# V of three head pairs in the first weight pass, and a pair's sums and weighted V behind the second block of scores of the next pair

## The edit

The columns of V are divided among the groups in another way: `V_WIDTHS` = (384, 384, 256) instead of four times 256. The first pass computes V of three pairs with the gates, 400 columns; one group of 384 columns (three pairs) stands behind the iteration p = 2; the group of the iteration p = 4 is gone; the last one keeps its 256. The weights of the 384-column group are three units of 128 columns by 1024 channels in three neighbouring slots, and its moving operand has three pieces of 128 columns, one out of each slot; it waits for the low parts of all three before its first matmul. The ring has five slots, the first two units have places of their own, and units 2 to 6 are loaded when the first pass is done. The sums of a pair go to bank 7, and `sums(p-1)` and `weighted_values(p-1)` are issued inside `scores(p)`, directly behind its second half. DVE takes the reciprocal before the maximum.

```diff
-VQ = 256
-VG = VQ + HEADS
+V_WIDTHS = (384, 384, 256)
+V_FIRST = (0, 3, 6)
+V_BEHIND = 2
+VG = V_WIDTHS[0] + HEADS
-RING_A, RING_B = 4, 16
+RING_A, RING_B = 5, 16
...
-        if p in (2, 4):
-            order += [("v", p // 2, 0), ("v", p // 2, 1)]
-    order += [("v", 3, 0), ("v", 3, 1)]
+        if p == V_BEHIND:
+            order += [("v", 1, i) for i in range(3)]
+    order += [("v", 2, 0), ("v", 2, 1)]
...
-        PV_BANKS, SUM_BANKS = [6] * (PAIRS - 1) + [4], [6] * (PAIRS - 1) + [5]
+        PV_BANKS, SUM_BANKS = [6] * (PAIRS - 1) + [4], [K1_BANK] * (PAIRS - 2) + [6, 5]
...
-                    if u >= RING_A:
+                    if u >= RING_A + 2:
                         sp.wait_ge(*used(u - RING_A))
...
             for p in range(2, PAIRS):
-                maximum(p)
-
                 if p < PAIRS - 1:
                     inverse_sums(p - 1)
+                maximum(p)
+
+                if p < PAIRS - 1:
                     q_scaled(p + 1)
                     shifted(p, 0)
                     shifted(p, 1)
-                    split_until(U["k", p + 1] + 3)
+                    split_until(U["k", p + 1] + (4 if p == V_BEHIND else 3))
...
+                if proj_bank(n) == K1_BANK and proj[n][1] > 1:
+                    pe.wait_ge(inv_done, proj[n][1] - 1)
...
+                if q == 1:
+
+                    dst = dst.rearrange("p (s n) -> p s n", s=3)
+                    slots = parts_a[:, 0:3 * 2048].rearrange("p (s n) -> p s n", s=3)
+                    lo, hi = slots[:, :, k * P:(k + 1) * P], slots[:, :, 1024 + k * P:1024 + (k + 1) * P]
+                    if t == 0 and k == 0:
+                        pe.wait_ge(w_lo, U["v", 1, 2] + 1)
...
                     if p < PAIRS - 1:
+                        if c and p:
+                            sums(p - 1)
+                            weighted_values(p - 1)
                         for k in range(4 * c, 4 * c + 4):
                             key_step(p + 1, 0, k)
...
                 scores(p)
                 if p < PAIRS - 1:
-                    if p:
-                        sums(p - 1)
                     queries(p + 1)
                     keys(p + 1, 1)
-                    if p:
-                        weighted_values(p - 1)
-                    if p in (2, 4):
+                    if p == V_BEHIND:
                         for t in range(NT):
-                            values(p // 2, t)
+                            values(1, t)
```

More of the change, by code:

```diff
@@ L169, in build @@
         VK = 80 * KB
-        v_sb = at("values", [P, NT * VQ], F32, VK)
+        v_sb = [at(f"values{g}", [P, NT * n], F32, VK + off) for g, (n, off) in enumerate(zip(V_WIDTHS, (0, 20 * KB, 0)))]
         k_sb = at("keys", [P, T], F32, VK + 16 * KB)
@@ L180, in build @@
         logit = [at(f"logit{i}", [P, NT * Q2], F32, LP + 9216 * i) for i in range(2)]
-        max_tmp = [at(f"max_tmp{i}", [P, NT * Q2 // 2], F32, LP + 18432 + 9216 * i) for i in range(2)]
+        max_tmp = [at(f"max_tmp{i}", [P, NT * Q2 // 2], F32, LP + 18432 + 4608 * i) for i in range(2)]
         OT = 180 * KB
@@ L249, in build @@
         vg_hi_done, vg_lo_done = sem("w_vg_hi"), sem("w_vg_lo")
+        w_in_first = [sem(f"w_in_first{i}") for i in range(2)]
         w_in_a = [sem(f"w_in_a{i}") for i in range(RING_A)]
@@ L290, in build @@
             proj += [("k", p + 1, 0), ("q", p + 1), ("k", p + 1, 1)]
-            if p in (2, 4):
-                proj += [("v", p // 2, t) for t in range(NT)]
-        proj += [("v", 3, t) for t in range(NT)]
+            if p == V_BEHIND:
+                proj += [("v", 1, t) for t in range(NT)]
+        proj += [("v", 2, t) for t in range(NT)]
         PROJ = {name: n for n, name in enumerate(proj)}
@@ L527, in v_part @@
                     act.wait_ge(gate_step, 1 if t >= 4 else 2)
[L528 to L530 removed]
+                elif q == 2 and t == 0:
+                    act.wait_ge(pv_full, V_FIRST[1])
+                w = V_WIDTHS[q]
+                act.activation(v_sb[q][:, t * w:(t + 1) * w], bank(proj_bank(n), w), ACT.Copy,
                                scale=rstd_col[:, t:t + 1]).then_inc(v_done, 1)
@@ L1084, in value_step @@
                 n = PROJ["v", q, t]
-                dst = bank(proj_bank(n), VQ)
-                u = U["v", q, k // 4]
-                _, lo, hi = slot_of(u)
-                c = slice(k % 4 * VQ, (k % 4 + 1) * VQ)
+                dst = bank(proj_bank(n), V_WIDTHS[q])
                 if k == 0:
                     bank_free(n)
-                if t == 0 and k % 4 == 0:
-                    pe.wait_ge(w_lo, SPLITS[u])
-                pe.matmul(dst, xg_hi_t(k, t * P, P), hi[:, c], start=(k == 0), stop=False)
-                pe.matmul(dst, xg_lo_t(k, t * P, P), hi[:, c], start=False, stop=False)
-                mm = pe.matmul(dst, xg_hi_t(k, t * P, P), lo[:, c], start=False, stop=(k == KD - 1))
+                if q == 1:
[4 more added lines that the diff above has]
+                        pe.wait_ge(w_lo, U["v", 1, 2] + 1)
+                else:
+                    u = U["v", 2, k // 4]
+                    c = slice(k % 4 * V_WIDTHS[2], (k % 4 + 1) * V_WIDTHS[2])
+                    lo, hi = (w[:, c] for w in slot_of(u)[1:])
+                    if t == 0 and k % 4 == 0:
+                        pe.wait_ge(w_lo, u + 1)
+                pe.matmul(dst, xg_hi_t(k, t * P, P), hi, start=(k == 0), stop=False)
+                pe.matmul(dst, xg_lo_t(k, t * P, P), hi, start=False, stop=False)
+                mm = pe.matmul(dst, xg_hi_t(k, t * P, P), lo, start=False, stop=(k == KD - 1))
                 if k == KD - 1:
@@ L1184, in weighted_values @@
                 out_v = bank(PV_BANKS[p], QN)
+                g = max(i for i, first in enumerate(V_FIRST) if first <= p)
                 for t in range(NT):
-                    pe.wait_ge(v_done, NT * (p // 2) + t + 1 if p > 1 else NT)
+                    pe.wait_ge(v_done, NT * g + t + 1 if g else NT)
                     if t % 4 == 0:
@@ L1269, in _ @@
                     for t in range(2, NT):
-                        values(3, t)
+                        values(2, t)
                     weighted_values(p - 1)
@@ L1512, in weight_units @@
     cut = {
-        "v": lambda q, half: tiles(w_qkv[half * HALF:(half + 1) * HALF], 2 * D + q * VQ, VQ),
+        "v": lambda g, i: (tiles(w_qkv, 2 * D + V_FIRST[1] * P + i * P, P) if g == 1 else
+                           tiles(w_qkv[i * HALF:(i + 1) * HALF], 2 * D + V_FIRST[2] * P, V_WIDTHS[2])),
         "k": lambda p: tiles(w_qkv, D + p * P, P),
```

74 lines of the change are left out of this document (41 added, 33 removed).

## The program it belongs to

```python
q, k, v = jnp.split(h @ w_qkv, 3, axis=-1)
log_f = jax.nn.log_sigmoid((h @ w_f + b_f).astype(jnp.float32))
cum = jnp.cumsum(log_f, axis=1)
logits = jnp.einsum('bqhd,bkhd->bhqk', q_i, k) * scale
logits = logits + (c_i.transpose(0, 2, 1)[..., :, None] - cum_t[..., None, :])
p = jax.nn.softmax(jnp.where(mask, logits, NEG_INF), axis=-1)
o = jnp.einsum('bhqk,bkhd->bqhd', p.astype(v.dtype), v)
x = x + o.reshape(B, S, D) @ w_o
```

## Where the time went without the edit

| | us |
|---|---|
| median of 3 runs | 511.44 |
| range of the runs | 511.38 to 511.73 |
| the profiled execution | 512.72 |
| its slowest core (core 1), first to last instruction | 510.9 |
| the other cores | 508.5 to 510.7 |
| PE busy on core 1 | 499.7 |

### Profiler output for the unedited kernel

How to read it: one execution, slowest core, us unless ns; L and a number is a source line. 1 busy time by engine, 2 the same in 40 slices (tenths; PEclk the granted TensorE clock), 3 DMA queues, 4 the chain that set the end, 5 groups by cost and what they waited for, 6 DMA issues and landing times.

```text
span 510.9 us, 8378 instructions; the slowest of 8 cores (508.5 to 510.9 us)
## 1 busy us (share of the span) xinstructions
PE 499.7 (98%) x3540; PEld 449.3 (88%) x3540; DVE 247.6 (48%) x350; ACT 246.7 (48%) x432; POOL 19.3 (4%) x30
## 2 busy tenths in 40 slices
PE   7999999999999999999999999999999999999994
PEld 4998878899888998789999999999999888888883
DVE  2964468531368115575211212110125777898873
ACT  5946874622755236755112000100015689998751
POOL 0000000000000000000000300000000000000000
PEclk9989999999999999999999999999999999999998
DMA  7912412110222012131199999989997499999941
GB/s 191 314 53 83 147 65 83 42 42 0 84 83 81 4 49 75 43 124 42 12 301 329 338 333 317 336 264 301 274 274 220 115 329 336 320 335 337 321 171 41
DMA packets 27428, 92.10 MB, mean 180 GB/s; under 512 B 3584, under 2 KB 5120, under 8 KB 27392
## 3 DMA queue, kind: packets, MB, share of 16 engines
q1 hardware_dynamic: 27104, 91.42, 55.8%
q10 hardware_dynamic: 288, 0.16, 0.1%
HBM read 91.04 MB, written 0.52 MB: 179 GB/s over the span
## 4 chain that ended last, share of the span: by engine, by line
PE 91%; DVE 3%; DMA 2%; ACT 2%; issue 1%; SPq 1%; ACTq 0%
PE acc L1373 12%; PE acc L1309 12%; PE acc L1113 6%; PE acc L1114 6%; PE acc L1115 6%; PE acc L1093 5%; PE acc L1094 5%; PE acc L1095 5%; PE acc L1170 3%; PE acc L1192 3%; PE acc L1284 3%; PE acc L1404 3%; PE acc L1439 3%; PE acc L1437 3%; PE acc L1438 3%; PE acc L1406 3%
## 5 line engine op out<-in xcount | busy, mean ns | idle before, releaser
L767 DVE TENSOR_TENSOR w_lob<-w_rawb,w_hib 128x1024 fp32r<-128x1024 f32 x66 | 76.8, 1220 | 6.3 <-ACT w_hib L516 5.9
L516 ACT ACTIVATE w_hib<-w_rawb 128x1024 fp32r<-128x1024 f32 x66 | 65.1, 1048 | 3.8 <-DMA w_rawb<-in_weights 3.6
L1309 PE MATMUL acc<-mlp_in,w_rawb 128*128 128x144 f32 x512 | 63.0, 286 | 0.0
L1373 PE MATMUL acc<-hidden,w_rawb 128*128 128x144 f32 x512 | 63.0, 286 | 0.0
L1373 PEld LDWEIGHTS acc<-hidden,w_rawb 128*128 128x128 f32 x512 | 62.8, 190 | 0.0
L1309 PEld LDWEIGHTS acc<-mlp_in,w_rawb 128*128 128x128 f32 x512 | 62.9, 190 | 0.0
L589 ACT ACTIVATE logit<-acc,neg_decay_cols,key_scale 128x144 f32<-128x144 f32 x128 | 48.2, 486 | 17.3 <-PE acc L1170 17.2
L1093 PE MATMUL acc<-w_hia,x_gain_parts 128*128 128x256 f32 x192 | 54.8, 286 | 0.0
L1094 PE MATMUL acc<-w_hia,x_gain_parts 128*128 128x256 f32 x192 | 54.3, 283 | 0.0
L1095 PE MATMUL acc<-w_loa,x_gain_parts 128*128 128x256 f32 x192 | 54.3, 283 | 0.0
L1113 PE MATMUL acc<-x_gain_parts,w_hia 128*128 128x512 f32 x128 | 51.6, 403 | 0.0
(11 more groups left out here) (184 smaller groups left out, 878.5 us busy)
## 6 DMA issues: line engine op xcount, KB each, us to landing
w_rawb<-in_weights SPq DMA_DIRECT2D x138, 512.0 KB, 9.1
w_rawa<-in_weights SPq DMA_DIRECT2D x21, 512.0 KB, 3.5
x_stage<-in_x_t SPq DMA_DIRECT2D x7, 512.0 KB, 11.2
w_vg_raw<-in_w_vg SPq DMA_DIRECT2D x7, 136.0 KB, 10.6
residual<-in_x_own SPq DMA_DIRECT2D x1, 576.0 KB, 6.3
w_rawq<-in_weights SPq DMA_DIRECT2D x1, 512.0 KB, 3.8
gain_row<-in_gain_out SPq DMA_DIRECT2D x1, 512.0 KB, 10.0
out<-y_nat SPq DMA_DIRECT2D x2, 256.0 KB, 2.3
```

The costliest lines, as they stand in the source:

```text
L516: act.activation(hi[:, :], raw[:, :], ACT.Copy).then_inc(w_hi, 1)
L767: dve.tensor_tensor(lo[:, :], raw[:, :], hi[:, :].bitcast(F32), ALU.subtract).then_inc(w_lo, 1)
L1309: mm = pe.matmul(bank(2 * (i % 3) + half, QN), slot_of(u)[0][:, k * P:(k + 1) * P], h_t[:, k * QN:(k + 1) * QN], start=(k == 0), stop=(k = ...
L1373: mm = pe.matmul(bank(DN0_BANKS[j % 2], QN), slot_of(u)[0][:, kk * P:(kk + 1) * P], hid[:, k * QN:(k + 1) * QN], start=(k == 0), stop=(k = ...
```

## On the chip

Run time stayed within half a per cent, down by 0.47%.

| | before | after |
|---|---|---|
| median of 5 runs, us | 511.44 | 509.07 |
| range of the runs | 511.37 to 511.73 | 508.96 to 509.37 |
| ratio, 95% interval | | 0.9953, 0.9939 to 0.9968 |
| the profiled execution | 512.72 | 508.96 |
| span of its slowest core | 510.9 (core 1) | 507.2 (core 3) |

The kernel is 2.4 us faster where 3.9 were forecast. The new median, 509.07, lies inside the range of 505.0 to 510.4, and the whole interval is beyond the 0.2% that can be told from nothing; the size was missed by 1.5 us. The two profiled executions differ by 3.8 us, but the one before lies 1.3 above its median and the one after is the fastest of five; the medians are what counts.

The account below looks back on a forecast made before the run. PE was taken as the bound, 91% of the chain. First pass +9.3, wider group -13.0, moved sums and weighted V -1.9, late queries +1.7 gave -3.9 us: 511.44 to 507.5, range 505.0 to 510.4.

Parts of the forecast that it names:

- Two groups of 256 become one of 384, -13.0: Groups of V in attention: 46.4 us goes and 33.4 comes, shorter by 13.0 us.
- rival 3: Groups of V: fixed cost not saved per matmul, 10.2 us won instead of 13.0, total 510.3; chance 0.07.
- Sums and weighted V behind the scores, -1.9: Attention iterations: cheaper edges inside float32 work, shorter by 1.9 us, bounds 0 and 2.7.
- Rival 4: Attention: scores do not join with the sums, 0 instead of 1.9 won, 509.4; chance 0.14.
- The wait of 1.7: Ahead of the 384-column group: late queries make PE wait for three low parts, longer by 1.7 us, once.
- Rival 2: Behind the wait ahead of the 384-column group: idle PE brings the clock down, +1.5 us, 509.0; chance 0.17.
- rival 1: 384-column group: jumps between its three pieces are slow, at 46 ns each 525.2 us; chance 0.06.
- First pass, the 168 matmuls, +9.0: Blocks 1 to 7: 168 matmuls at 0.180 instead of 0.1266 us, longer by 9.0 us.
- First pass, the fall of the clock, kept: Behind the one-column matmuls: a clock fall of the same length, some 1.5 us, costs the same again.
- rival 5: First pass: slowest core has no fall of the clock, 1.5 us more go, 506.0; chance 0.14.
- Block 0 mostly waits for data ... I put this at +0.5: First pass, start of block 1: wider low weight part and 200 KB DMA add 0.5 us, between nothing and 1.
- no other wait of PE above 1 us: Sign of being right: before the output product, PE waits above 1 us only ahead of the 384-column group.

Follow-up runs that it names:

- e1: Changed kernel with only the new widths of V; sums, weighted V, reciprocal and bank of the sums in their old places; 510.2 us, ratio 0.9969.
- e2: Kernel before with only the move of sums, weighted V and reciprocal, widths of V as before; 508.7 to 510.2 us, ratio 0.9954.
- e3: Changed kernel with two of the three low parts made on DVE before the queries are scaled; 507.7 us, ratio 0.9922.
- e7: Changed kernel with the 384-column group's moving operand read in one piece instead of three, so another V is computed; one execution, 509.09 us.
- e4: Changed kernel with three instead of two matmuls on zeros ahead of the first matmul of V; 507.9 us, ratio 0.9926.
- e10: Changed kernel with two low parts early on DVE and a third matmul on zeros; 506.37, 506.39 and 507.45 us, ratio 0.9886.
- e8: Kernel before with one instead of two matmuls on zeros ahead of block 0; one execution, 511.57 us.

## Afterwards

### Why the prediction was right or wrong

- **Two groups of 256 become one of 384, -13.0.** Right. 33.49 us against 33.4, and 12.9 less by `e1`. The pace read between the rows of 256 and 512 columns, 13 to 14 ns above the columns, held for 384 (0.1734 us, 13 ns above). So rival 3 fell: the fixed cost is saved with each matmul. By the formula of the Trainium skill, "TensorE: Matmul & The Clock Gate", section Back-to-back issue gap, 384 columns would take 0.1625 us, an estimate; the trace has 0.1734 inside the group and 0.1744 with its edges.
- **Sums and weighted V behind the scores, -1.9.** Right, and a little small. `e2` gives 2.55 in that stretch, and `e3` against `e1`, with waits of 0.2 and 0.3, 2.1. Rival 4 fell: scores and sums join (0.29 us for the sums). The bounds of 0 and 2.7 held.
- **The wait of 1.7.** Right in size (1.66) and cause (`e3`); in its working 100.56 + 5.95 is 106.5 and not 106.6, so it gives 1.6. It did not bring the clock down: the matmuls behind it go at 0.1734 from the third on. Rival 2 fell.
- **The three pieces** of rival 1 cost nothing (`e7`).
- **First pass, the 168 matmuls, +9.0.** Right to 0.35: 9.35 from block 1 to the first key. 400 columns took (41.36 - 14.64) / 147 = 0.182 us and not the interpolated 0.180.
- **First pass, the fall of the clock, kept.** Wrong. From the one-column matmuls to the first key it is 5.6 us on every core of after, `e1`, `e3`, `e4` and `e10`; no fall. With 272 columns one core of eight had it before, cores 0, 1 and 3 of `e2`, and none of `e8`. The condition of rival 5, a first pass with no fall, came true. It was worth less than 1.5 us: the slowest core of the median run spans 511.44 - 1.8 = 509.6, 1.1 above core 3 with its 508.5, and a fall is not all that makes a core slow. In the profiled execution core 0 spans 510.7 with no fall; from the output product to its end it takes 257.0 us where core 3 takes 255.1, and PE waits there in the last MLP, which the forecast did not look at:

```profile
485.19 0.50 PE L1437 MATMUL acc<-w_hib,hidden_parts 128*128 128x512 f32 x1 [0.65 <-DVE hidden_parts L1020]
```

  How much of the 1.1 the falls make in the runs without a trace is open. Rival 5's time, 506.0, did not come, because of the next point.
- **First pass, "Block 0 mostly waits for data ... I put this at +0.5". This is the step that failed.** On the cores at the full clock it was right: on the five that reach it by the fifth matmul block 1 starts at 12.68 on the mean, against 12.13 on the same cores before. But it took the cushion as large enough and the clock of block 0 as given. The cushion on cores 2 and 3 was 1.20 and 0.57 us; where the clock stays low, the 21 matmuls ahead of L1227 take 6.08 us and not 4.19, and block 1 starts up to 2.95 us later. In sum: the fastest core goes from 508.5 to 504.7, -3.8, as forecast. The slowest core of the median run stood 1.1 above that before, and stands 507.3 - 504.7 = 2.6 above it now (509.07 - 1.76 is the span 507.3), 2.45 of them by the start of block 1 where a trace shows it (14.64 against 12.19). The difference is the 1.5 us that are missing, and the third matmul on zeros brings 1.3 of them back (506.0 for 507.3). The 508.5 is of one execution. In 24 others of the kernel before, timed with the runs above, the fastest core has 508.2 and the slowest 510.2 by the medians, in the five of the changed kernel 504.7 and 507.3: by these the fastest gains 3.5, the slowest 2.9, and the distance grows by 0.6 only. So the direction is sure, and the size of the loss lies between the two.
- **Luck.** The two misses have opposite signs, a fall of the clock that no longer comes and a low clock at the start that was not there. That no more than 1.5 us is missing is due to that, and not to the working. One of the named signs failed as well, no other wait of PE above 1 us: ahead of the first matmul of V it waits 1.57 and 1.74 us on cores 6 and 5.

The account of the profiled executions closes on core 3: +2.95 for block 1, +9.34 to the first key, -13.36 to the output product, -0.23 behind it, together -1.30, which is 507.2 - 508.5.

What stays open: which core gets the low clock. The Trainium skill, "TensorE: Matmul & The Clock Gate", section What's actually happening, says that the point at which the clock rises varies from run to run of one kernel, with the moment of its first matmul. The rows agree in that cores with the same work and nearly the same wait part (0.55 us on core 2, full pace; 0.70 on core 1, low); what sets the moment, no run here shows.

### What to carry to other kernels

Where a stage is bound by PE, fewer and wider matmuls are worth their fixed cost (13 to 14 ns each here), and short float32 pieces belong next to other float32 work (2.1 to 2.55 us saved in six iterations here). Before widening work in a stage that waits for data, read how long PE waits there and what the same work costs at the low clock: here a cushion of 1.2 us was gone, the wider first operand came later, and on some cores the clock stayed at 1.2 GHz for the first four microseconds of it, which one more matmul on zeros won back. Make the sum on marks of all cores, fastest and slowest, and not on the one core that the profile shows first.

### What the runs showed of the hardware

- The low clock at the start is not in the record of the granted clock. The window of `e8` in which matmuls of 272 columns take 0.227 us reads 1.00 in the column PEclk, where the fall in the earlier trace rows reads 0.60. Columns by window: us, busy time of PE, PEld, DVE, ACT and POOL, PEclk, DMA share, GB/s.

```profile
5.67:10.57 4.90, 4.90 (x21) 4.90 (x22) 1.84 (x4) 3.32 (x6) 0.00 (x0) 1.00 0.91 266
```

- 400 columns take 0.182 us from start to start, 15 ns above their columns, where 256, 272, 384 and 512 take 13 to 14. What sets this apart was not tried.
- A moving operand of three pieces out of three slots goes at the pace of one in a single piece (0.1734 us for 384 columns in both).
